# Expert blocks of 64 rows on two column halves, overflow blocks of 128, and rows scattered to their places

## The chip, the cores and the metric

One Trainium2 chip, one core. The metric is the device time of one launch in microseconds (us); everything is float32. TensorE is called PE below, VectorE DVE, ScalarE ACT, GpSimd POOL, SyncE SP.

## What is computed

One decoder layer for a prompt of 512 tokens and 8 x 4 sample tokens, 544 tokens of width 1024 in all: norm and modulation, a mixing sub-layer (latent attention beside forgetting attention, with a paged cache for the sample tokens), and a mixture of experts. The change lies in the mixture alone:

```python
def hier_moe(h, lw):                       # D = 1024, 4 groups of 8 experts, D_EXPERT = 256
    t = h.reshape(-1, d)
    p_grp = softmax(t @ w_group_router + b_group_router);  g_idx = argmax(p_grp);  g_w = p_grp[g_idx]
    e_sel = (t @ w_expert_router + b_expert_router)[g_idx]
    top_w, top_i = top_k(softmax(e_sel), 2);  top_w /= sum(top_w)
    combine = g_w * top_w at the two chosen experts of the chosen group, 0 elsewhere
    for each expert e:
        act = silu(t @ w_gate[e]) * (t @ w_up[e]) * combine[:, e]
        y += act @ w_down[e]
```

Each token goes to 2 of 32 experts, so 1088 (token, expert) pairs are spread over 32 experts as the router decides. setup_inputs draws all tensors at random from a seed (0 where none is given).

## The kernel before

The program is written out by hand for five engines, with one block of code each, joined by semaphores. SP issues nearly all loads, POOL the gathers, ACT the stores of the expert outputs.

**Beginning.** SP loads w_ada in twelve pieces, then w_in in four, and behind them w_uq, w_uk and w_uv (lines 363 to 365). PE needs these three after the fourth w_in block (line 851).

**Attention.** A loop over 8 heads and samples runs to `loop_done`. Behind it SP loads the constants of the mixture (line 386), fills the eight overflow blocks of `y_rows` with constants (line 388), waits for these to land (line 389), writes zeros into a table `block_rows` (line 391), and only then loads w_o (line 392). PE multiplies by w_o (lines 1202 to 1212), normalizes and modulates, computes router logits, and transposes the rows back (lines 1223 to 1230); ACT and DVE copy them to `xn2`, and SP writes them to `h2_rows` in DRAM (line 415).

**Routing.** DVE picks the experts and, with prefix sums on PE, finds for each pair its position in its expert's block (lines 1770 to 1806). With CAP = 128 an expert's first 128 rows go to its own block, further ones to one of OVER = 8 overflow blocks. POOL scatters the token numbers into `block_rows` by ten indirect DMAs (line 523), reads the table back (line 527), and casts it (line 529).

**Expert loop.** 32 steps. POOL gathers 128 rows by their list into `hg` (line 536, two buffers). PE transposes them (`rows_T`, 8 transposes), multiplies by gate and up side by side (`gate_up`, 8 products of 512 columns), transposes the activations (`act_T`, 2), and multiplies by w_down (`down`, 4 products of 512 columns). ACT takes the silu of the gate half (line 736) and copies the output out of PSUM (line 744); DVE multiplies (line 1819) and copies the transposed rows and activations (lines 1810, 1813). PE's order in a step is gate_up(n), rows_T(n+1), down(n-1), act_T(n). SP keeps four sets of weights: expert n+4 is loaded once down(n) is done (line 421). ACT stores 128 rows of the result (line 746).

**Overflow.** Every engine reads a flag, the number of overflow blocks in use, and where it is above 0 runs all OVER blocks one after another, without any overlap between blocks (SP lines 426 to 438, POOL 539 to 547, ACT 756 to 767, PE 1309 to 1322, DVE 1837 to 1845).

**End.** POOL gathers the two result rows of each token from `y_rows` (line 556); DVE weighs, norms and adds.

Of the kernel before, what the change touches and what calls it, by code (L numbers as in the profile page):

```python
# [14 lines left out]
I32 = mybir.dt.int32  # L15
U32 = mybir.dt.uint32
# [22 lines left out]
CAP = P  # L39
KB = -(-TOK // CAP)  # L40
NCOL = EXP * KB
OVER = 2 * TOK // CAP
# [61 lines left out]
def moe_constants():  # L104

    p = np.arange(P)
    tab = {}
    tab["token"] = np.arange(NT)[None, :] * P + p[:, None]
    tab["first_row"] = np.tile(CAP * np.arange(EXP), (P, 1))
    tab["first_block"] = np.tile(KB * np.arange(EXP), (P, 1))  # L110
    k, e = 1 + p // EXP, p % EXP
    tab["over_block"] = (KB * e + k)[:, None]
    tab["over_expert"] = e[:, None]
    tab["zeros"] = np.zeros((P, NCOL))
    return side_by_side(tab)
# [26 lines left out]
def layer(nc, a, o, cst, where, h2_rows, block_rows, y_rows, cst2, where2):  # L142
# [3 lines left out]
    with ExitStack() as ctx:  # L146
# [146 lines left out]
        act_s, act_u = sb(F, plus(EW, 4096)), sb(F, plus(EW, 4352))  # L293
        actT = split(sb(2 * P, plus(EW, 4608)), b=P)
        hgT = split(sb(KD * P, HT0), b=P)
        ysb = [sb(D, plus(HT0, D)), sb(D, plus(HT0, 2 * D))]
# [6 lines left out]
        tabf = qflat[:, 960:960 + NCOL]  # L303
        tabi = qflat[:, 960 + NCOL:960 + 2 * NCOL].bitcast(U32)
# [3 lines left out]
        placef = split(krT4[:, 0:4 * NT], b=NT)  # L308
        placei = split(krT4[:, 20:20 + 4 * NT], b=NT).bitcast(U32)
        wsel = split(krT4[:, 40:40 + 2 * NT], b=NT)  # L310
        over = krT4[:, 64:64 + P]
        overT, rank, osel = krT4[:, 304:304 + P], krT4[:, 193:194], krT4[:, 280:280 + 2 * OVER]
        ybase = [krT4[:, 432 + EXP * q:432 + EXP * (q + 1)] for q in range(2)]
        olistf = krT4[:, 204:204 + 2 * OVER + 1]
        olisti = krT4[:, 224:224 + 2 * OVER + 1].bitcast(I32)
        ocolf = krT4[:, 250:251]
        ocoli = krT4[:, 251:252].bitcast(U32)
# [3 lines left out]
        y_blocks = y_rows.rearrange("(c p) n -> c p n", p=CAP)  # L321
# [10 lines left out]
        def _(sp):  # L332
# [20 lines left out]
            for i in range(4):  # L353
# [58 lines left out]
            for t in range(NT):  # L412
                sp.wait_ge(sem("h2_a"), t + 1)
                sp.wait_ge(sem("h2_d"), t + 1)
                sp.dma_start(h2_rows[t * P:t * P + rows[t], :], xn2[t % 2][0:rows[t], :]).then_inc(sem(f"h2_out{t % 2}"), 16)
# [9 lines left out]
            flag = sp.value_load(olisti[0:1, 2 * OVER:2 * OVER + 1], min_val=0, max_val=OVER)  # L425
            with sp.If(flag > 0):
                sp.wait_ge(sem("down"), EXP)
                for m in range(OVER):
                    if m:
                        sp.wait_ge(sem("down"), EXP + m)  # L430
                    c = sp.value_load(olisti[0:1, m:m + 1], min_val=0, max_val=NCOL - 1)
                    e = sp.value_load(olisti[0:1, OVER + m:OVER + m + 1], min_val=0, max_val=EXP - 1)
                    load_expert(e, 0, sem("ew_in0"))
                    sp.dma_start(ocolf, block_rows[:, bass.ds(c, 1)], allow_slow_non_contiguous=True).then_inc(sem("ocol_in"), 16)
                    sp.wait_ge(sem("y_taken"), EXP + 2 * m + 2)
# [11 lines left out]
        def _(pool):  # L447
            pool.memset(x[:, PT, :], 0.0).then_inc(sem("x_zeroed"), 1)
            ptab = idx[:, NB * (NC + 1):NB * (NC + 1) + NB].bitcast(I32)
# [65 lines left out]
            pool.wait_ge(sem("const2_in"), 16)  # L515
# [3 lines left out]
            pool.wait_ge(sem("table_zero"), 16)  # L519
            flat_table = block_rows.rearrange("p (n o) -> (p n) o", o=1)  # L520
            for t in range(NT):
                for j in range(2):
                    pool.indirect_dma_start(out=flat_table, in_=C2["token"][0:rows[t], t:t + 1], in_offset=None,  # L523
# [3 lines left out]
            pool.dma_start(tabf, block_rows).then_inc(sem("table_in"), 16)  # L527
            pool.wait_ge(sem("table_in"), 16)
            pool.tensor_copy(tabi, tabf).then_inc(sem("placei"), 1)
            pool.wait_ge(sem("placei"), 2)  # L530
            pool.wait_ge(sem("h2_out0"), 48)
            pool.wait_ge(sem("h2_out1"), 32)
# [5 lines left out]
            flag = pool.value_load(olisti[0:1, 2 * OVER:2 * OVER + 1], min_val=0, max_val=OVER)  # L538
            with pool.If(flag > 0):
                pool.wait_ge(sem("h_ps"), EXP)  # L540
                for m in range(OVER):
# [1364 lines left out]
```

## Time and profile before

| | |
|---|---|
| median of 3 runs | 1781.99 us (1771.97 to 1782.39) |
| the profiled execution: its time, its span | 1779.94 us, 1778.0 us |
| PE busy | 1454.5 us (82%) |
| DVE, ACT, POOL busy | 524.6, 318.4, 205.7 us |
| mean granted clock of PE | 0.888 of full |
| moved by DMA | 353.25 MB, 199 GB/s over the span |

A line of the timeline gives the start, the duration, the engine, the line in kernel.py (779 is the helper for every matrix product, 782 that for every transpose), output and input with their shape, and a count. An fp32 product stands as two records: `x16` over 512 columns are the 8 products of one gate_up. `128*64` would be a stationary matrix of 128 rows and 64 columns. In square brackets stand the idle time before and what ended it. "PEld" is PE's weight load, "SPq" the issue of a DMA on SP. The granted clock is given as a share of full speed: 1.00 is 2.4 GHz, 0.50 is 1.2 GHz.

### The profile page before, as it was taken

To read this page: it belongs to the slowest core of one execution; us is meant where nothing else is said; L and a number is where in the kernel's file an instruction comes from. 1 tells how busy PE (TensorE), PEld (TensorE's weight loads), DVE (VectorE), ACT (ScalarE), POOL (GpSimd) and SP (SyncE) were. 2 spreads that over 40 slices of the span, in tenths; PEclk is the share of its full clock that TensorE was granted. 3 is DMA by queue.
4 is the path that set the end of the run, shared out by engine and by line. 5 is a ranking of instruction groups with operands and counts; after the bars stand their busy time and mean duration, and the time that the engine had idled before them with its cause. 6 is when DMAs were issued, how large, how long until landed. Compare 5 with 4: busy or idle time off the path is not lost.

```text
span 1778.0 us, 27384 instructions
## 1 busy us (share of the span) xinstructions
PE 1454.5 (82%) x10745; PEld 819.6 (46%) x10745; DVE 524.6 (30%) x1252; ACT 318.4 (18%) x665; POOL 205.7 (12%) x231
## 2 busy tenths in 40 slices
PE   5979996498887979799887979869625999999980
PEld 1234333265555656566565656623622444444430
DVE  0030004433343434333343434311351111111115
ACT  2010001022222213132222313200300111111111
POOL 1000000112112111211211121000002000000002
PEclk8989997799898979897898979989657999999995
DMA  9852001275646454654646554490041999999934
GB/s 289 313 188 77 0 3 56 77 270 200 241 149 229 160 210 149 246 190 153 247 164 213 181 206 167 158 326 0 30 163 61 352 369 364 373 365 368 366 134 138
DMA packets 138375, 353.25 MB, mean 199 GB/s; under 512 B 13286, under 2 KB 80950, under 8 KB 120723
## 3 DMA queue, kind: packets, MB, share of 16 engines
q0 software_dynamic: 27472, 177.58, 28.0%
q1 hardware_dynamic: 106188, 157.25, 25.8%
q10 hardware_dynamic: 4608, 16.78, 2.3%
q8 instruction: 94, 1.54, 0.3%
q14 instruction: 13, 0.11, 0.0%
HBM read 323.47 MB, written 28.11 MB: 198 GB/s over the span
## 4 chain that ended last, share of the span: by engine, by line
PE 69%; issue 16%; DVE 8%; ACT 3%; DMA 3%; POOL 1%; SPq 1%; DVEq 0%; ACTq 0%; POOLq 0%
PE ps L779 53%; PE ps L782 16%; DMA region<-in_w_ada_dram 1%; DVE region L1569 1%; DVE ps L1565 1%; DMA region<-y_rows,region 1%; DVE region L1664 1%; ACT region L657 1%; DVE region L1612 1%; ACT region L649 0%; POOL block_rows L523 0%; DMA region<-in_cache_fox_k_dram,region 0%; DVE region L1628 0%; DVE region L1536 0%; DVE region L1470 0%
## 5 line engine op out<-in xcount | busy, mean ns | idle before, releaser
L779 PE MATMUL ps<-region 128*32 128x128 f32 (+11 forms) x8444 | 1143.5, 349 | 113.8 <-ACT region L657 19.2
L779 PEld LDWEIGHTS ps<-region 128*32 128x32 f32 (+5 forms) x8444 | 550.0, 135 | 614.2 <-issue 525.9
L782 PE MATMUL ps<-region 128*128 128x128 f32 (+3 forms) x2301 | 386.9, 300 | 162.1 <-issue 43.5
L782 PEld LDWEIGHTS ps<-region 128*128 128x128 f32 (+3 forms) x2301 | 277.8, 153 | 294.8 <-issue 203.1
L1536 DVE COPY region<-ps 128x512 f32<-128x512 f32 x128 | 88.6, 692 | 188.6 <-PE ps L782 188.6
L625 ACT ACTIVATE region<-ps 128x512 f32<-128x512 f32 x128 | 76.5, 597 | 171.2 <-PE ps L782 171.1
L480 POOL DMA_INDIRECT region<-in_cache_fox_v_dram,region x64 | 59.9, 936 | 340.7 <-PE ps L779 242.9
L480 POOL DMA_INDIRECT region<-in_cache_fox_k_dram,region x64 | 59.9, 937 | 274.7 <-PE ps L782 181.2
L1819 DVE TENSOR_TENSOR region<-region,ps 128x256 f32<-128x256 f32 x32 | 13.5, 422 | 222.3 <-ACT region L736 222.3
L649 ACT ACTIVATE region<-ps,region 128x128 f32<-128x128 f32 (+3 forms) x64 | 33.7, 527 | 205.8 <-DVE region L1570 114.2
L480 POOL DMA_INDIRECT region<-h_rows,region x32 | 30.0, 938 | 305.9 <-PE ps L782 305.1
L736 ACT ACTIVATE region<-ps 128x256 f32<-128x256 f32 x32 | 12.3, 383 | 254.7 <-PE ps L779 254.7
L744 ACT ACTIVATE region<-ps 128x1024 f32<-128x1024 f32 x32 | 32.8, 1023 | 126.4 <-PE ps L779 126.4
L1810 DVE COPY region<-ps 128x1024 f32<-128x1024 f32 x32 | 39.2, 1225 | 25.0 <-PE ps L782 23.9
L1392 DVE COPY region<-ps 128x512 f32<-128x512 f32 (+2 forms) x10 | 6.7, 671 | 129.5 <-PE ps L779 129.5
L625 ACT ACT_TABLE_LOAD x8 | 10.3, 1283 | 187.8 <-PE ps L782 187.8
L1583 DVE RECIPROCAL region<-region 128x1 f32<-128x1 f32 x64 | 10.5, 164 | 98.5 <-PE ps L779 98.5
L1565 DVE TENSOR_TENSOR ps<-ps,region 128x128 f32<-128x128 f32 x64 | 19.2, 300 | 57.8 <-PE ps L779 55.7
L1813 DVE COPY region<-ps 128x256 f32<-128x256 f32 x32 | 13.6, 425 | 75.7 <-PE ps L782 75.7
L1344 DVE TENSOR_TENSOR region<-ps,region 9x512 f32<-9x512 f32 x12 | 8.2, 680 | 93.6 <-PE ps L779 93.6
L480 POOL DMA_INDIRECT region<-in_cache_fox_logf_dram,region x8 | 7.7, 965 | 227.8 <-DVEq L1496 225.7
L630 ACT ACTIVATE region<-ps 128x512 f32<-128x512 f32 x32 | 19.1, 597 | 57.7 <-PE ps L782 57.7
(226 smaller groups left out, 543.4 us busy)
## 6 DMA issues: line engine op xcount, KB each, us to landing
region<-in_w_gate_dram SPq DMA_DIRECT2D x32, 1024.0 KB, 8.9
region<-in_w_up_dram SPq DMA_DIRECT2D x32, 1024.0 KB, 11.5
region<-in_w_down_dram SPq DMA_DIRECT2D x32, 1024.0 KB, 14.5
region<-in_w_ada_dram SPq DMA_DIRECT2D x12, 2048.0 KB, 8.0
y_rows<-region ACTq DMA_DIRECT2D x32, 512.0 KB, 7.8
region<-in_w_in_dram SPq DMA_DIRECT2D x3, 2048.0 KB, 7.9
region<-in_x_prompt_dram SPq DMA_DIRECT2D x2, 2048.0 KB, 16.9
y_rows<-region SPq DMA_DIRECT2D x8, 512.0 KB
```

The costliest lines, as they stand in the source:

```text
L480: pool.indirect_dma_start(out=dst, out_offset=None, in_=rows_, in_offset=bass.IndirectOffsetOnAxis(ap=index, axis=0)).then_inc(done, 16)
L625: act.activation(kTs[:, (c % 2) * CJ + j % CJ, :], tb, ACT.Copy).then_inc(*took(("k", j)))
L630: act.activation(latTs[c % 2], tb, ACT.Copy).then_inc(*took(("lat", c)))
L649: act.activation(Pp[i % 2][:, 0:n], bank(i % 2, n), ACT.Exp, bias=nm[:, i:i + 1], scale=MLA_SCALE if i % 2 == KIND_M else 1.0, accum_out=p ...
L657: act.activation(ptp[m % 2][:, 0:n], tb[:, 0:n], ACT.Copy).then_inc(*took(("pt", m)))
L744: act.activation(ysb[q % 2], ps[:, 2048:3072], ACT.Copy).then_inc(sem("y_taken"), 1)
L779: return pe.matmul(out, l, r, start=start, stop=stop, skip_group_check=True)
L782: return pe.transpose(out, in_, ident[0:in_.shape[0], 0:in_.shape[0]])
L1536: cp(kTs[:, (c % 2) * CJ + j % CJ, :], tb).then_inc(*took(("k", j)))
L1565: nxt(tt(sc[:, qb * P:n], sc[:, qb * P:n], C["causal"], ALU.add))
L1569: nxt(dve.tensor_reduce(nm[:, i:i + 1], sc, AX.X, ALU.max, negate=True))
L1810: return cp(hgT.rearrange("p k n -> p (k n)"), ps[:, 0:D])
```

## The change

- An expert's own block is CAP = 64 rows. Overflow blocks are OB = 128 rows, KB - 1 = 4 of them at most per expert, OVER = 2 * 544 // 65 = 16 in all (8 before).
- A row is laid out as two halves of 512 columns: half 0 of 64 rows on partitions 0 to 63, half 1 on partitions 64 to 127. rows_T is 4 transposes in place of 8.
- gate_up writes the gate part to PSUM partitions 0 to 63 and the up part to partitions 64 to 127, with two products of 256 columns each on a stationary 128 x 64; down does the same with the two halves of its 1024 output columns.
- ACT copies gate and up to `gu_s`, PE transposes both together, ACT takes the silu and DVE the product on the transposed side.
- The rows are no longer kept in `h2_rows` and gathered by a list: five tiles `h2r` keep them in SBUF, and POOL scatters whole rows to their places in `hs_rows` by ten indirect DMAs. Loads of a block are then two direct DMAs of 64 x 512. The table and its reading back go.
- `hs_rows` (4096 rows of 1024) is filled with zeros by eight DMAs near the beginning, ahead of w_uq, w_uk and w_uv on SP. The fills of `y_rows` and of the table ahead of w_o go.
- The overflow code does its blocks of 128 rows as two halves of 64, thus 2 * OVER = 32 steps.

```diff
-CAP = P
-KB = -(-TOK // CAP)
-OVER = 2 * TOK // CAP
+CAP = 64
+OB = 128
+KB = 1 - (CAP - TOK) // OB
+OVER = 2 * TOK // (CAP + 1)
+YROWS = EXP * CAP + OVER * OB
...
+            sp.wait_ge(sem("zeroed"), 1)
+            for q in range(8):
+                sp.dma_start(hs_rows.rearrange("(p c) (h n) -> p (c h) n", p=P, h=2)[:, 8 * q:8 * q + 8, :],
+                             zero.unsqueeze(1).broadcast_to([P, 8, 512])).then_inc(sem("hs_zero"), 16)
             sp.wait_ge(sem("modT"), 1)
             sp.dma_start(wuq[:, :, :], ...
...
             sp.dma_start(moe_tab, cst2).then_inc(sem("const2_in"), 16)
-            for m in range(OVER):
-                sp.dma_start(y_blocks[EXP + m], ctab[:, 0:D]).then_inc(sem("c_in"), 16)
-            sp.wait_ge(sem("c_in"), 32 + 16 * OVER)
-            sp.wait_ge(sem("const2_in"), 16)
-            sp.dma_start(block_rows, C2["zeros"]).then_inc(sem("table_zero"), 16)
             sp.dma_start(wo[:, :, :], ...
...
-            for t in range(NT):
-                sp.wait_ge(sem("h2_a"), t + 1)
-                sp.wait_ge(sem("h2_d"), t + 1)
-                sp.dma_start(h2_rows[t * P:t * P + rows[t], :], ...
...
             with sp.If(flag > 0):
                 sp.wait_ge(sem("down"), EXP)
                 for m in range(OVER):
                     if m:
-                        sp.wait_ge(sem("down"), EXP + m)
+                        sp.wait_ge(sem("down"), EXP + 2 * m)
...
                     load_expert(e, 0, sem("ew_in0"))
...
-                    sp.dma_start(y_blocks[EXP + m], ysb[0]).then_inc(sem("y_out0"), 16)
-                    sp.wait_ge(sem("y_out0"), 8 * EXP + 16 * (m + 1))
+                    for half in range(2):
+                        n = 2 * m + half
+                        sp.wait_ge(sem("y_taken"), EXP + n + 1)
+                        for h in range(2):
+                            sp.dma_start(y_blocks[EXP + n, h], ysb[0][64 * h:64 * h + 64, :]).then_inc(sem("y_out0"), 16)
+                        sp.wait_ge(sem("y_out0"), 16 * EXP + 32 * (n + 1))
...
             for t in range(NT):
                 for j in range(2):
-                    pool.indirect_dma_start(out=flat_table, in_=C2["token"][0:rows[t], t:t + 1], ...
+                    pool.indirect_dma_start(out=hs_rows, in_=h2r[t][0:rows[t], :], in_offset=None,
                                             out_offset=bass.IndirectOffsetOnAxis(ap=placei[0:rows[t], j, t:t + 1], axis=0)
...
-                gather(hg[n % 2], h2_rows, tabi[:, KB * n:KB * n + 1], sem(f"hg_in{n % 2}"))
+                for h in range(2):
+                    pool.dma_start(hg[n % 2][CAP * h:CAP * h + CAP, 0:512], h_blocks[n, h]).then_inc(sem(f"hg_in{n % 2}"), 16)
...
             def gate_up(q):
                 for k in range(KD):
-                    l = mm(bank(2), hgT[:, k, :], wgu[q][:, k, :], k == 0, k == KD - 1)
+                    mm(bank(2)[0:CAP, 0:F], hgT[:, k, :], wgu[q][:, k, 0:F], k == 0, k == KD - 1)
+                    l = mm(bank(2)[CAP:2 * CAP, 0:F], hgT[:, k, :], wgu[q][:, k, F:2 * F], k == 0, k == KD - 1)
...
             def down(q):
-                for half in range(2):
-                    for k in range(2):
-                        l = mm(bank(4 + half), actT[:, k, :], wdn[q][:, k, half * 512:half * 512 + 512], k == 0, k == 1)
+                for k in range(2):
+                    for half in range(2):
+                        l = mm(bank(4)[CAP * half:CAP * half + CAP, :], actT[:, k, :], wdn[q][:, k, half * 512:half * 512 + 512], k == 0, k == 1)
...
-                then(ts(over[:, (k - 1) * EXP:k * EXP], cnt_ps[:, NT, :], -1.0 - CAP * k, None, ALU.is_le))
+                then(ts(over[:, (k - 1) * EXP:k * EXP], cnt_ps[:, NT, :], -1.0 - CAP - OB * (k - 1), None, ALU.is_le))
...
-                then(tt(both[:, :, :], both[:, :, :], scr32[:, :, :], ALU.add))
...
-            then(ts(place[:, :, :], place[:, :, :], float(NCOL), None, ALU.mult))
-            then(stt(place[:, :, :], both[:, :, :], 1.0 - CAP * NCOL, place[:, :, :], ALU.mult, ALU.add))
-            then(tt(place[:, :, :], place[:, :, :], eb, ALU.add))
             for j in range(2):
-                for kind, v in enumerate((place, yplace)):
-                    then(tt(scr32[:, :, :], pick[j][:, :, :], v[:, :, :], ALU.mult))
-                    then(dve.tensor_reduce(placef[:, 2 * kind + j, :], scr32[:, :, :], AX.X, ALU.add))
+                then(tt(scr32[:, :, :], pick[j][:, :, :], yplace[:, :, :], ALU.mult))
+                then(dve.tensor_reduce(placef[:, j, :], scr32[:, :, :], AX.X, ALU.add))
```

## Rows read from the trace of the kernel before

**Rows 1.** Busy time by stretch: window, then PE, PEld, DVE, ACT, POOL, clock, DMA, GB/s
```profile
1400.00:1500.00 100.00, 100.00 (x301) 48.88 (x300) 18.33 (x27) 12.61 (x18) 8.17 (x9) 1.00 1.03 368
```

**Rows 2.** Timeline of PE in one step of the expert loop
```profile
1384.04 1.04 PE L782 MATMUL ps<-region 128*128 128x128 f32 x8
1384.92 3.60 PE L779 MATMUL ps<-region 128*128 128x512 f32 x8
1388.35 0.38 PE L782 MATMUL ps<-region 128*128 128x128 f32 x2
1388.57 7.03 PE L779 MATMUL ps<-region 128*128 128x512 f32 x16
```

**Rows 3.** DMA issues of the whole span: count, KB each, median us to landing
```profile
region<-in_w_gate_dram SPq DMA_DIRECT2D x32, 1024.0 KB, 8.9
...
y_rows<-region ACTq DMA_DIRECT2D x32, 512.0 KB, 7.8
```

**Rows 4.** The load of expert 2: SP's first issue, and w_down's time to landing
```profile
1291.43 0.42 SPq L407 DMA_DIRECT2D region<-in_w_gate_dram  x1
1293.56 0.87 SPq L407 DMA_DIRECT2D region<-in_w_down_dram  x1
...
region<-in_w_down_dram SPq DMA_DIRECT2D x1, 1024.0 KB, 10.3
```

**Rows 5.** Timeline of PE: 16 attention products on stationary 128 x 32 in four column groups
```profile
1130.98 1.08 PE L779 MATMUL ps<-region 128*32 128x128 f32 x32
```

**Rows 6.** Timeline of SP and PE from the end of attention to w_o
```profile
1148.15 8.12 SPq L388 DMA_DIRECT2D y_rows<-region  x8
1160.93 0.43 SPq L392 DMA_DIRECT2D region<-in_w_o_dram  x1
1173.82 70.55 PE L779 MATMUL ps<-region 128*128 128x512 f32 x160 [15.27 <-DMA region<-in_w_o_dram]
```

**Rows 7.** Timeline of DVE in the routing
```profile
1317.80 0.33 DVE L1792 TENSOR_TENSOR region<-region 128x160 f32<-128x160 f32 x1
...
1326.29 0.32 DVE L1802 TENSOR_TENSOR region<-region 128x160 f32<-128x160 f32 x1
```

**Rows 8.** Timeline of POOL and PE: scatter, table read, and first rows
```profile
1330.50 1.05 POOL L523 DMA_INDIRECT block_rows<-region  x1 [0.46 <-issue]
...
1341.98 0.86 POOL L523 DMA_INDIRECT block_rows<-region  x1 [0.30 <-issue]
1344.22 0.60 POOL L527 DMA_DIRECT2D region<-block_rows  x1 [1.39 <-DMA block_rows<-region]
...
1351.54 1.94 PE L782 MATMUL ps<-region 128*128 128x128 f32 x8 [25.49 <-DMA region<-h_rows,region]
```

**Rows 9.** PE's first gate_up after a pause, and the stretch in which the clock rose
```profile
1354.89 8.53 PE L779 MATMUL ps<-region 128*128 128x512 f32 x16 [1.41 <-DVE region L1810]
...
1357.00:1358.00 1.00, 1.00 (x2) 0.35 (x2) 0.00 (x0) 0.00 (x0) 0.00 (x0) 0.61 0.21 82
```

**Rows 10.** Timeline of ACT and DVE, and the page's groups of PSUM copies (busy, mean ns)
```profile
1384.24 0.38 ACT L736 ACTIVATE region<-ps 128x256 f32<-128x256 f32 x1 [6.06 <-PE ps L779]
...
L1536 DVE COPY region<-ps 128x512 f32<-128x512 f32 x128 | 88.6, 692 | 188.6 <-PE ps L782 188.6
L625 ACT ACTIVATE region<-ps 128x512 f32<-128x512 f32 x128 | 76.5, 597 | 171.2 <-PE ps L782 171.1
```

**Rows 11.** ACT's stores of expert outputs, line 746: time to landing
```profile
DMA to landing us min/median/max: 2.6/7.8/8.7
```

**Rows 12.** Timeline of PE and POOL at the end of the expert loop
```profile
1719.43 3.67 PE L779 MATMUL ps<-region 128*128 128x512 f32 x8 [1.07 <-ACT region L744]
...
1729.76 0.94 POOL L480 DMA_INDIRECT region<-y_rows,region  x1 [47.16 <-DMA y_rows<-region]
```

**Rows 13.** Timeline of SP and PE around the load of w_uk
```profile
160.19 0.58 SPq L363 DMA_DIRECT2D region<-in_w_uq_dram  x1
...
264.81 1.03 PE L782 MATMUL ps<-region 128*64 128x128 f32 x8
```

More of the change, by code:

```diff
@@ L139, with layer @@
               + [(kind, i + (kind == "pt")) for i in range(3, 7) for kind in ("po", "pt")] + [("po", 7), "of", "om"])
-def layer(nc, a, o, cst, where, h2_rows, block_rows, y_rows, cst2, where2):
+def layer(nc, a, o, cst, where, hs_rows, y_rows, cst2, where2):
     U = Units(LOOP_UNITS)
@@ L292, in layer @@
         hg = [sb(D, plus(EW, 2048)), sb(D, plus(EW, 3072))]
[L293 to L296, printed above, removed]
+        gu_s, act_s = sb(F, plus(EW, 4096)), split(sb(2 * CAP, plus(EW, 4352)), b=CAP)
+        actT = split(sb(2 * CAP, plus(EW, 4480)), b=CAP)
+        hgT = split(sb(KD * CAP, HT0), b=CAP)
+        ysb = [sb(512, plus(HT0, D)), sb(512, plus(HT0, D + 512))]
+        h2r = [sb(D, plus(ZF0, 6144)), hg[0], hg[1], xn2[0], xn2[1]]
+        zero = sb(512, plus(SCR, 20480))
         pair = [[sb(D, plus(ZF0, D * (2 * q + j))) for j in range(2)] for q in range(2)]
@@ L555, in _ @@
                 for j in range(2):
-                    gather(pair[t % 2][j][0:rows[t], :], y_rows, placei[0:rows[t], 2 + j, t:t + 1], sem(f"pair_in{t % 2}"))
+                    gather(pair[t % 2][j][0:rows[t], :], y_rows, placei[0:rows[t], j, t:t + 1], sem(f"pair_in{t % 2}"))
         @block.scalar
@@ L756, in _ @@
             with act.If(flag > 0):
-                act.wait_ge(sem("y_out1"), 16 * (EXP // 2))
-                act.wait_ge(sem("y_out0"), 16 * (EXP // 2))
-                for m in range(OVER):
-                    act.wait_ge(sem("gu"), EXP + m + 1)
-                    act.activation(act_s, bank(2, F), ACT.Silu).then_inc(sem("silu"), 1)
-                    act.wait_ge(sem("down"), EXP + m + 1)
-                    if m:
-                        act.wait_ge(sem("y_out0"), 8 * EXP + 16 * m)
-                    for half in range(2):
-                        act.activation(ysb[0][:, half * 512:half * 512 + 512], bank(4 + half), ACT.Copy).then_inc(sem("y_taken"), 1)
+                act.wait_ge(sem("y_out1"), 32 * (EXP // 2))
@@ new lines, in _ @@
+                act.wait_ge(sem("y_out0"), 32 * (EXP // 2))
+                for n in range(2 * OVER):
+                    act.wait_ge(sem("gu"), EXP + n + 1)
+                    act.activation(gu_s, bank(2, F), ACT.Copy).then_inc(sem("gu_taken"), 1)
+                    act.wait_ge(sem("a_ps"), EXP + n + 1)
+                    act.activation(act_s[:, :, :], split(bank(3, 2 * P), b=P)[:, :, 0:CAP], ACT.Silu).then_inc(sem("silu"), 1)
+                    act.wait_ge(sem("down"), EXP + n + 1)
+                    if n:
+                        act.wait_ge(sem("y_out0"), 16 * EXP + 32 * n)
+                    act.activation(ysb[0], bank(4), ACT.Copy).then_inc(sem("y_taken"), 1)
@@ L1288, in step @@
                 pe.wait_ge(sem("h_taken"), n + 1)
+                if not first:
+                    pe.wait_ge(sem("gu_taken"), n)
                 gate_up(q).then_inc(sem("gu"), 1)
@@ L1293, in step @@
                     step_down(n - 1, (q - 1) % 4)
-                pe.wait_ge(sem("act_u"), n + 1)
+                pe.wait_ge(sem("gu_taken"), n + 1)
+                if not first:
+                    pe.wait_ge(sem("a_taken"), n)
                 act_T().then_inc(sem("a_ps"), 1)
@@ L1806, in _ @@
-            dve.tensor_reduce(olistf[:, 2 * OVER:2 * OVER + 1], over, AX.X, ALU.add).then_inc(sem("placed"), 1)
+            then(ts(olistf[:, 0:OVER], bank(2)[:, 0:OVER], -1.0, None, ALU.mult))
+            dve.tensor_reduce(olistf[:, OVER:OVER + 1], over, AX.X, ALU.add).then_inc(sem("placed"), 1)
             def rows_in():
-                return cp(hgT.rearrange("p k n -> p (k n)"), ps[:, 0:D])
+                return cp(hgT.rearrange("p (h j) n -> p j h n", h=2), ps[:, 0:512].rearrange("p (j h n) -> p j h n", j=4, h=2))
@@ L1812, in act_in @@
             def act_in():
-                return cp(actT.rearrange("p k n -> p (k n)"), bank(3)[:, 0:2 * P])
-            def dve_step(n, first=False, last=False):
-                dve.wait_ge(sem("silu"), n + 1)
-                if not first:
-                    dve.wait_ge(sem("a_ps"), n)
-                tt(act_u, act_s, bank(2)[:, F:2 * F], ALU.mult).then_inc(sem("act_u"), 1)
+                return tt(actT[:, :, :], act_s[:, :, :], split(bank(3, 2 * P), b=P)[:, :, CAP:2 * CAP], ALU.mult)
@@ L1820, in dve_step @@
+            def dve_step(n, last=False):
                 if not last:
+                    dve.wait_ge(sem("gu"), n + 1)
                     dve.wait_ge(sem("h_ps"), n + 2)
                     rows_in().then_inc(sem("h_taken"), 1)
-                dve.wait_ge(sem("a_ps"), n + 1)
+                dve.wait_ge(sem("silu"), n + 1)
+                if not (isinstance(n, int) and n == 0):
+                    dve.wait_ge(sem("down"), n)
                 act_in().then_inc(sem("a_taken"), 1)
@@ L1902 @@
     cst2 = nc.dram_tensor("moe_constants_dram", table2.shape, _mybir.dt.float32, kind="ExternalInput").ap()
-    layer(nc, ins, outs, cst, where, h2_rows, block_rows, y_rows, cst2, where2)
+    layer(nc, ins, outs, cst, where, hs_rows, y_rows, cst2, where2)
     r = _run(nc, [arrays], core_ids=[0])
```

160 lines of the change are left out of this document (70 added, 90 removed).

## Prediction

> **What bounds the kernel now.** First the table of busy time: PE is busy for 82% of the span and its clock is mostly granted in full, so PE is the engine to ask about, stage by stage. Then the stage that the change touches most, the expert loop. In a stretch of 100 us within it PE is busy for all of it, at clock 1.00, and the DMA engines are full as well, at 368 GB/s [rows 1]. The timeline shows why: rows_T, down, act_T and gate_up follow one another without a gap and take 11.4 us together, and no record of PE in that loop waits for anything [rows 2]. So a step is set by PE. But the transfers stand right behind it. A step moves 3 x 1.05 MB of weights, 0.52 MB of stored rows [rows 3], and 0.52 MB of gathered rows (128 x 1024 x 4 bytes): 4.19 MB, which in 11.4 us is the 368 GB/s. The third view is that of the stages in front of the loop, where PE waits: 15.3 us for w_o [rows 6] and 25.5 us for the first rows [rows 8]. The fourth is the list of DMA issues for what is not there: w_gate is loaded 32 times, once per expert [rows 3]. The overflow blocks, which would load it eight times more, did not run. Their price is in no row.
>
> **Does the overflow run now?** That decides the case, and data answer it, not the trace. I took the reference's own router on the tensors that setup_inputs draws with no seed given: the fullest expert gets 67 rows, the next ones 64, 63 and 52. With seeds 1 to 7 the fullest gets 102, 94, 70, 81, 80, 70 and 75. All lie between 65 and 128: none overflows blocks of 128, each overflows blocks of 64. The flag becomes 1 or more, and the code then runs all 16 blocks, each as two halves, whatever the flag's value.
>
> **The loop of 32 steps.** Does a product on one column half overlap with that on the other? A gate_up has 7.03 us for 16 records of 512 columns [rows 2], 0.44 each, so a record of 128 columns takes 0.11 us alone and 32 of them 3.5 us; where they go to four column groups in turn, 32 took 1.08 us [rows 5], 3.2 times faster. For two groups I take the full factor of 2: gate_up 3.5 us, down 1.8, rows_T (four of eight) 0.5, act_T 0.4, together 6.2 us of PE per step. The transfers fall only to 3.67 MB, for the weights stay: at 368 GB/s 10.0 us. So the loop becomes bound by weights, PE waiting some 4 us in each step. Bounds: 9.5 us if smaller transfers cost nothing, 11.4 if they eat the saving. The first four experts lie in SBUF beforehand in both kernels. Expert 4 is asked for when down(0) is done, 14 us after the start (rows_T, copy, two gate_up, the first one cold, and down); 28 loads at 10.0 and a landing of 2.6 [rows 11] make 297 us; the last expert's gate_up, two down, act_T and what ACT and DVE do between them add 9: 306 us. Before, it was 1351.54 to 1723.10 [rows 8, 12], 371.6 us. **Change: -66 us** (-85 to 0).
>
> **In front of it.** w_o is issued at 1160.93 because eight fills, their landing and the table's zeros stand ahead of it from 1148.15 on [rows 6]; now it goes out at that time, **-12.8 us**. (PE idled 15.3 us for w_o, so the whole shift fits into its wait.) In the routing, 13 small DVE operations go, 11 of some 0.36 us with the gap behind them [rows 7] and 2 shorter ones: **-4.4 us**. The scatter: ten indirect DMAs started 1.28 us apart, and 21.0 us after the first one PE had its rows [rows 8]. Now the ten carry 4.46 MB, 12.1 us at 368 GB/s, plus a landing of 2.6, where the last issue plus landing gives 15.0: I take 15.3; the first block's two direct DMAs (0.6 each, 0.3 in front of each [rows 8]) and landing add 3.7, so 19: **-2 us** (-4 to +2). The former waits of ACT, DVE and PE for the writes to h2_rows go at 0 to -1 us; I take nothing.
>
> **Costed at nothing:** the zero fill, 16.8 MB or 46 us at 368 GB/s, on SP ahead of w_uq, w_uk and w_uv. Those went out at 160.19 and PE needed them at 264.81 [rows 13]. They land at about 160 + 46 + 10 = 216 instead, 49 us ahead of need; w_in, issued before the fill, keeps its place. The cover is PE's three remaining w_in blocks; without it the fill would cost up to its 46 us. Loads of experts 2 and 3 now start earlier, no longer behind the row writes: hidden in both kernels. Two stores per block on ACT's queue in place of one are hidden while PE waits for weights.
>
> **The overflow, 16 blocks in a row.** SP waits until both halves' outputs have landed before it reads the next expert number and loads 3 MB into the one buffer used; so nothing of block m+1 but its row load and rows_T lies under block m. One block:
> - reading the register: no row shows one; nearest is POOL's 0.46 before its first DMA, and 1.39 after a landing [rows 8]. I take 0.5 (0 to 1.4).
> - the load: from gate's issue at 1291.43 to w_down's landing at 1293.56 + 10.3 are 12.4 us, with another expert's transfers behind it [rows 4]; three quarters of w_o's 12.9 [rows 6] are 9.7. By size, 3.15 MB / 368 GB/s + 2.6 = 11.1. I take 11.3 (9.7 to 12.4).
> - first half: PE comes out of a pause. After one, gate_up took 8.53 us instead of 7.03 and the clock rose on the way [rows 2, 9], +1.5. So gate_up 5.0, act_T 0.4, down 1.8; ACT's copy 0.38 and silu 0.38 at most, copy out 0.60 [rows 10]; DVE's product 0.4; seven hand-overs at 0.2, the gap between gate_up's end at 1384.04 and ACT's start [rows 2, 10]: 10.4 us.
> - second half: rows_T 0.5, DVE's copy 0.69 [rows 10] and two more hand-overs, but gate_up 3.5: 10.5 us. It starts only when ACT has taken the first half's output.
> - two stores of 0.4 and a landing of 2.6 [rows 11]: 3.5 us.
>
> Together 36.2 us, times 16: **+579 us**. With all terms at their low ends (clock up, hand-overs of 0.14) 31.5, or 504 us; at their high ends, the second gate_up cold too, 40.6, or 650 us.
>
> **The end.** From the last down to the gather of the pairs were 6.7 us [rows 12], now counted within the last block; 1.5 us come back since PE makes the gate rows only after the overflow: **-5 us**.
>
> **Sum:** 1778.0 - 12.8 - 4.4 - 2 - 66 - 5 + 579 = 2267 us of span, and with the 1.9 us by which the execution's time exceeds its span 2269 us. That execution, at 1779.94, lies 2 us below the median of 1781.99.
>
> **Rivals.**
> 1. The clock stays low in the overflow. PE then waits for weights for more than half of each block, and this profile shows it at 0.50 after such pauses [rows 9]. At 1.2 GHz every PE term doubles: first half 14.6 us, second 16.7, a block 46.6, in all 746 us: 2436 us. If the same holds in the main loop, a step takes 12.5 us of PE instead of 10.0, and the total is 2530. Against it: the clock rose within gate_up [rows 9]. The Trainium skill speaks for it (TensorE: Matmul & The Clock Gate, "Loop structure matters more than you think"): a loop that waits for a transfer between its products runs them cold. By that rule the sum would be this rival's, by the first gate_up [rows 9] it is mine; those rows agree as far as the start of a burst goes.
> 2. The column halves don't overlap. Then each half step costs 5.3 us more, 170 us over 32 of them, and a PE step of 11.5 us leaves the main loop no gain: 2269 + 170 + 66 = 2505 us. Against it stand the attention products [rows 5], though these are groups of 32 columns, not 64.
> 3. The other side: the overflow is skipped. It turns on one number: with no expert above 64 rows the flag is 0, and 1778.0 - 19 - 66 + 2 give 1695 us. For it speaks only that the fullest expert of the first draw is three rows over; against it, all eight draws.
>
> **How the numbers follow.** My forecast 0.73, rival 1 0.15, rival 2 0.07, rival 3 0.05. The likeliest case by itself spans 2194 (1778 with a low overflow of 504) to 2340 (650). To leave out no more than 2 in 10 the range reaches from just below that to the lower form of rival 1: 2185 to 2450. Time can be told from no change from about 1% on. Faster by over 1% is rival 3 alone, 0.05; within 1% nothing ends, 0.01 for a skipped overflow with no gain left; slower 0.94.
>
> **What would show it.** Loads of w_gate: 48 in place of 32 (32 would be rival 3). Between the last down of step 31 and the gather of pairs: some 580 us, with PE busy in about 14 of every 36 and DMA in about 9. In the main loop: steps of 10 us, PE waiting for in_w_down_dram, gate_up near 3.5 us (7 us at a clock of 1.00 is rival 2, at 0.50 rival 1). w_o's products from about 1161 on, PE's first rows near 1332. It is wrong if blocks of the overflow overlap, if the register read or the stores' landing takes many us, or if w_uk arrives after 265.

## The result, and the profile after

The changed kernel takes 2251.66 us (median of 4 runs, 2249.52 to 2256.43), the kernel before, timed beside it, 1782.19 us: a ratio of 1.265, 95% interval 1.260 to 1.269. The forecast was 2269 us.

The profiled execution spans 2248.4 us in place of 1778.0. The difference of 470.4 us by stages, each read between the same two instructions of the two timelines:

| stage | before | after | change | predicted |
|---|---|---|---|---|
| start to PE's first rows of expert 0 | 1351.5 | 1325.5 | -26.1 | -19 |
| first rows to the end of the last down | 371.6 | 324.3 | -47.3 | -66 |
| last down to the gather of the pairs | 6.7 | 547.5 | +540.8 | +572 |
| gather of the pairs to the end | 48.2 | 51.2 | +2.9 | +1.5 |

(The predicted -5 for the end is made of two parts: 6.7 us that fall away in the third stage, and 1.5 that come back in the fourth. The table sets each against its stage.)

PE's first rows and its last down in the timeline of the changed kernel:

```profile
1325.45 1.09 PE L779 MATMUL ps<-region 128*128 128x128 f32 x4 [20.78 <-DMA region<-hs_rows]
...
1646.17 3.57 PE L776 MATMUL ps<-region 128*64 128x512 f32 x8 [2.40 <-DVE region L1805]
```

The page of the changed kernel: busy time, and three of its DMA groups (count, KB each, median us to landing).

```profile
PE 1571.2 (70%) x12601; PEld 893.5 (40%) x12601; DVE 517.4 (23%) x1271; ACT 354.1 (16%) x793; POOL 241.1 (11%) x326
...
region<-in_w_gate_dram SPq DMA_DIRECT2D x48, 1024.0 KB, 11.9
...
y_rows<-region ACTq DMA_DIRECT2D x64, 128.0 KB, 6.3
y_rows<-region SPq DMA_DIRECT2D x64, 128.0 KB, 2.4
```

w_gate is loaded 48 times where it was 32 [rows 3], and SP stores 64 pieces: all 16 overflow blocks run. That alone excludes rival 3. One of these blocks in the timeline of the changed kernel, from one load to the next (some rows left out):

```profile
1720.09 0.38 SPq L402 DMA_DIRECT2D region<-in_w_gate_dram  x1
...
1731.35 5.49 PE L776 MATMUL ps<-region 128*64 128x256 f32 x32 [14.27 <-DMA region<-in_w_down_dram]
...
1736.88 0.38 ACT L757 ACTIVATE region<-ps 128x256 f32<-128x256 f32 x1 [20.50 <-PE ps L776]
...
1737.32 0.44 PE L779 MATMUL ps<-region 128*128 128x128 f32 x2 [0.47 <-ACT region L757]
1737.79 0.28 ACT L759 ACTIVATE region<-ps 128x128 f32<-128x128 f32 x1 [0.53 <-PE ps L779]
1738.10 0.29 DVE L1805 TENSOR_TENSOR region<-region,ps 128x128 f32<-128x128 f32 x1 [20.29 <-ACT region L759]
...
1738.44 1.94 PE L776 MATMUL ps<-region 128*64 128x512 f32 x8 [0.69 <-DVE region L1805]
...
1740.42 0.60 ACT L763 ACTIVATE region<-ps 128x512 f32<-128x512 f32 x1 [2.36 <-PE ps L776]
...
1742.52 3.67 PE L776 MATMUL ps<-region 128*64 128x256 f32 x32 [0.79 <-DVE region L1802]
...
1749.78 0.60 ACT L763 ACTIVATE region<-ps 128x512 f32<-128x512 f32 x1 [2.36 <-PE ps L776]
...
1754.06 0.39 SPq L402 DMA_DIRECT2D region<-in_w_gate_dram  x1
```

Read down the first column: the load takes 11.3 us (to 1731.35), the first half 9.7 (to 1741.02, when ACT's copy ends), the second 9.4 (to 1750.38), then come 3.7 for the two stores, their landing and the register, 34.0 us in all. PE waits 14.27 us for w_down, and no other engine computes while the weights are loaded. Thirty-two of these halves serve, with the tensors drawn here, the three rows by which the fullest expert exceeds 64.

In the main loop, PE at two successive steps:

```profile
1473.01 6.65 PE L776 MATMUL ps<-region 128*64 128x256 f32 x32 [5.29 <-DMA region<-in_w_down_dram]
...
1482.41 3.67 PE L776 MATMUL ps<-region 128*64 128x256 f32 x32
...
1493.67 6.56 PE L776 MATMUL ps<-region 128*64 128x256 f32 x32 [4.77 <-DMA region<-in_w_down_dram]
```

Now PE waits for weights, 5 us in every second step, where before it had no gap [rows 2]. The same stretches by busy time, clock and DMA (window, PE, PEld, DVE, ACT, POOL, granted clock, DMA share, GB/s), the last three within the first of these steps and the step behind it:

```profile
1400.00:1500.00 100.00, 71.43 (x442) 39.45 (x438) 9.12 (x19) 11.60 (x28) 9.27 (x18) 0.88 1.07 354
...
1473.01:1476.30 3.29, 3.29 (x16) 2.13 (x18) 0.00 (x0) 0.00 (x0) 0.00 (x0) 0.50 1.09 372
1476.30:1479.60 3.30, 3.30 (x19) 1.78 (x15) 0.00 (x0) 0.00 (x0) 0.00 (x0) 0.58 1.05 390
1482.41:1486.08 3.67, 3.67 (x34) 2.27 (x34) 0.29 (x1) 0.70 (x2) 0.00 (x0) 1.00 1.11 328
```

Behind its wait of 5.29 us PE ran gate_up at the lower level, 0.50 of full speed, and the clock came back near its end; the next step had 1.00. The rate is 354 GB/s where it was 368 [rows 1].

In front of the loop, PE's first product with w_o and POOL's scatter:

```profile
1156.77 71.45 PE L776 MATMUL ps<-region 128*128 128x512 f32 x160 [3.08 <-DMA region<-in_w_o_dram]
```

```profile
1306.73 1.04 POOL L516 DMA_INDIRECT hs_rows<-region  x1 [0.51 <-issue]
...
1318.13 0.86 POOL L516 DMA_INDIRECT hs_rows<-region  x1 [0.30 <-issue]
1322.01 2.18 POOL L524 DMA_DIRECT2D region<-hs_rows  x4 [3.02 <-DMA hs_rows<-region]
```

PE's wait for w_o is 3.08 us where it was 15.27 [rows 6]. From the first scatter to PE's first rows, at 1325.45, are 18.7 us where it was 21.0 [rows 8].

### The profile page after: what moved, and what is told of

The parts are those of the page before. It is cut to its first block, busy times and chain, and to the rows that moved or that the text cites. A ratio compares the mean times of both kernels' runs of the same rounds, so it can differ in the third digit from the quotient of the medians.

```text
span 2248.4 us, 31887 instructions
## 1 busy us (share of the span) xinstructions
PE 1571.2 (70%) x12601; PEld 893.5 (40%) x12601; DVE 517.4 (23%) x1271; ACT 354.1 (16%) x793; POOL 241.1 (11%) x326
## 4 chain that ended last, share of the span: by engine, by line
PE 51%; SPq 13%; issue 13%; DMA 12%; DVE 7%; ACT 4%; POOL 1%; DVEq 0%; ACTq 0%; POOLq 0%
PE ps L776 39%; PE ps L779 12%; SPq L402 11%; DMA region<-in_w_down_dram 9%; DMA y_rows<-region 2%; DMA region<-in_w_ada_dram 1%; ACT region L763 1%; DVE region L1571 1%; ACT region L757 1%; DVE ps L1567 1%; DVE region L1802 1%; DVE region L1666 0%; DVE region L1614 0%; DVE region L1805 0%; ACT region L645 0%
## 5 line engine op out<-in xcount | busy, mean ns | idle before, releaser
L776 PE MATMUL ps<-region 128*32 128x128 f32 (+12 forms) x10236 | 1226.6, 365 | 439.2 <-DMA region<-in_w_down_dram 304.8
L776 PEld LDWEIGHTS ps<-region 128*32 128x32 f32 (+8 forms) x10236 | 624.5, 137 | 934.6 <-issue 766.1
L779 PE MATMUL ps<-region 128*128 128x128 f32 (+3 forms) x2365 | 407.6, 300 | 194.4 <-issue 43.8
L1805 DVE TENSOR_TENSOR region<-region,ps 128x128 f32<-128x128 f32 x64 | 18.5, 289 | 521.6 <-ACT region L759 404.0
L1538 DVE COPY region<-ps 128x512 f32<-128x512 f32 x128 | 88.6, 692 | 183.3 <-PE ps L779 183.3
L1802 DVE COPY region<-ps 128x512 f32<-128x512 f32 x64 | 44.3, 692 | 301.1 <-PE ps L779 301.1
L613 ACT ACTIVATE region<-ps 128x512 f32<-128x512 f32 x128 | 76.5, 597 | 165.9 <-PE ps L779 165.8
L533 POOL DMA_DIRECT2D region<-hs_rows x64 | 33.0, 520 | 516.7 <-PE ps L779 516.7
L757 ACT ACTIVATE region<-ps 128x256 f32<-128x256 f32 x32 | 12.3, 383 | 410.9 <-PE ps L776 410.9
L524 POOL DMA_DIRECT2D region<-hs_rows x64 | 33.1, 522 | 260.4 <-PE ps L779 251.0
L722 ACT ACTIVATE region<-ps 128x256 f32<-128x256 f32 x32 | 12.3, 384 | 218.3 <-PE ps L776 218.3
L1585 DVE RECIPROCAL region<-region 128x1 f32<-128x1 f32 x64 | 10.5, 164 | 99.0 <-PE ps L776 99.0
L763 ACT ACTIVATE region<-ps 128x512 f32<-128x512 f32 x32 | 19.1, 597 | 75.5 <-PE ps L776 75.5
L734 ACT ACTIVATE region<-ps 128x512 f32<-128x512 f32 x32 | 19.1, 597 | 69.3 <-PE ps L776 69.3
## 6 DMA issues: line engine op xcount, KB each, us to landing
region<-in_w_up_dram SPq DMA_DIRECT2D x48, 1024.0 KB, 15.3
```

Of the source, the lines that this page charges most:

```text
L524: pool.dma_start(hg[n % 2][CAP * h:CAP * h + CAP, 0:512], h_blocks[n, h]).then_inc(sem(f"hg_in{n % 2}"), 16)
L613: act.activation(kTs[:, (c % 2) * CJ + j % CJ, :], tb, ACT.Copy).then_inc(*took(("k", j)))
L757: act.activation(gu_s, bank(2, F), ACT.Copy).then_inc(sem("gu_taken"), 1)
L763: act.activation(ysb[0], bank(4), ACT.Copy).then_inc(sem("y_taken"), 1)
L776: return pe.matmul(out, l, r, start=start, stop=stop, skip_group_check=True)
L779: return pe.transpose(out, in_, ident[0:in_.shape[0], 0:in_.shape[0]])
```

## The experiments

The questions: is the whole loss the overflow, and nothing else of the change (e2)? What is in a block (e3)? Is the pairing of the column halves what makes gate_up short (e4)? Is the main loop bound by the weights, and why at 354 GB/s (e5, e8)? What did w_o bring (e6)? And can the change be had without the loss (e1, e7, e8)? The kernels that skip overflow blocks also fill the overflow part of y_rows with zeros, by four DMAs beside the eight of hs_rows.

**e2: no overflow.** The branch is never entered, so that the rows beyond 64 of an expert are left out.

```diff
-            with sp.If(flag > 0):
+            with sp.If(flag > OVER):
```

> The changed kernel with the overflow never entered (the three rows beyond 64 of one expert are left out of the result), y_rows zeroed as in the run with used blocks. It measures what all other parts of the change bring by themselves. My theory: 547 us from the last down of step 31 to the gather of pairs become some 7, so about 1707 us (1698 to 1715), one block, 33 to 36 us, below the run with used blocks. Rival (some of the other parts' gain depends on the overflow, as the preloads do on time): above 1730 us.

Measured: 1706.57 us, a ratio of 0.958 to the kernel before (0.953 to 0.963). So the change without its overflow gains some 75 us, and the overflow is 545 us of 2252, as the third line of the table says. Apart from the four fills, which lie early, only the entry into the branch differs.

**e3: one load.** The sixteen blocks run as before, but the weights are loaded for the first alone (the others compute with these).

```diff
-                    load_expert(e, 0, sem("ew_in0"))
+                    if m == 0:
+                        load_expert(e, 0, sem("ew_in0"))
```

> The changed kernel with the weights of the overflow loaded for block 0 alone; blocks 1 to 15, which hold no rows on this draw, run with the weights that lie there. My theory (a load of 11.3 us plus 1.8 us of a cold first gate_up stand on the path of each block, and without the load PE also no longer waits for the stores): a block is two halves of 9.4 us, 18.7 in place of 34.2, so 15 x 15.5 = 232 us go: about 2020 us. Rival (the hand-overs and the stores' landing bind, the load hides behind them): less than 100 us go, above 2150 us.

Measured: 2028.12 us, 223.5 below the changed kernel, 14.9 for each of 15 loads. In the profiles the third stage fell from 547.5 to 318.0 us, 15.3 for each (and attention ended 12 us later in that of e3). PE, in the timeline of e3:

```profile
1894.72 3.67 PE L777 MATMUL ps<-region 128*64 128x256 f32 x32 [0.78 <-DVE region L1803]
...
1904.08 3.67 PE L777 MATMUL ps<-region 128*64 128x256 f32 x32 [0.78 <-DVE region L1803]
...
1913.43 3.67 PE L777 MATMUL ps<-region 128*64 128x256 f32 x32 [0.78 <-DVE region L1803]
```

A half follows a half every 9.35 us, 18.7 for a block, and no gate_up is slow. The other 15.3 of a block's 34.0 are the load (11.3) and what it brings: the wait for the stores ahead of it (3.7, no longer on the path here) and the first gate_up at a lowered clock (5.49 in place of 3.67, at a granted clock of 0.66 in place of 1.00); against these stand 1.4 us of rows_T and DVE's copy, which the load hid. Over half of a block's time remains without any load; it is the chain in which PE, ACT and DVE work one after another. Of the 9.35 us of a half, PE's products take 6.7.

**e4: halves not in turn.** gate_up does its eight products on the gate half and then its eight on the up half; down likewise.

```diff
                 for k in range(KD):
                     mm(bank(2)[0:CAP, 0:F], hgT[:, k, :], wgu[q][:, k, 0:F], ...)
-                    l = mm(bank(2)[CAP:2 * CAP, 0:F], hgT[:, k, :], wgu[q][:, k, F:2 * F], ...)
+                for k in range(KD):
+                    l = mm(bank(2)[CAP:2 * CAP, 0:F], hgT[:, k, :], wgu[q][:, k, F:2 * F], ...)
```

> The changed kernel with the two column halves no longer alternating: all eight products of gate, then all eight of up; in down first one half's products, then the other's. Same instructions, other order. My theory (two halves overlap only where neighbours in the order go to different halves): gate_up 7.0 us in place of 3.67, down 3.6 in place of 1.94; the overflow's 32 steps cost 5.0 more each, 160 us, and a main step of 11.8 us of PE takes the lead again over 10.5 of transfers, 38 us more: about 2450 us. Rival (the halves overlap in any order): within 10 us of the changed kernel, 2252 us.

Measured: 2363.89 us, 112 above the changed kernel and 86 below what the theory gave. Main loop of e4, and one second half of its overflow:

```profile
1453.92 6.29 PE L776 MATMUL ps<-region 128*64 128x256 f32 x32 [1.35 <-DMA region<-in_w_down_dram]
...
1460.72 1.94 PE L776 MATMUL ps<-region 128*64 128x512 f32 x8
...
1464.45 6.29 PE L776 MATMUL ps<-region 128*64 128x256 f32 x32 [1.41 <-DMA region<-in_w_down_dram]
...
1692.61 6.31 PE L776 MATMUL ps<-region 128*64 128x256 f32 x32 [0.78 <-DVE region L1803]
```

```profile
1400.00:1500.00 100.00, 87.07 (x443) 48.46 (x440) 9.11 (x19) 12.19 (x29) 9.28 (x18) 1.00 1.07 350
```

The pairing is what counts: the same 32 records take 6.3 us one half after the other and 3.67 in turn, both at the full clock. down did not change, 1.94 us in either order; what distinguishes its 4 products on a half from gate_up's 8 these runs don't show. In the overflow the longer gate_up stands on the path: the stage grew from 547.5 to 637.9 us, 5.6 for a block. In the main loop it cost next to nothing, 330.6 us against 324.3. There the theory went wrong: PE waited for the weights 1.4 us in each step in place of 5 in every second one, its clock stayed at 1.00, and the step was 10.5 us as before. That shows at once that weights, and not PE, set the step of the main loop. Another 9 us of the 105 between the two spans lie ahead of the loop (PE's first rows at 1334.41 against 1325.45); the end of attention moves by several us from execution to execution (next).

**e6: w_o first.** The kernel before, with w_o issued ahead of the fills of y_rows and of the table; nothing else is changed.

> The kernel before with one part of the change alone: w_o is issued ahead of the eight fills and the table's zeros. My theory: PE's 15.3 us of waiting for w_o shrink by about 12.5 us and nothing behind takes it back: 1782 becomes about 1770 us. Rival (what follows is held by the fills or the table anyway): within 3 us of the kernel before.

Measured: 1774.28 us, a ratio of 0.996 (0.993 to 0.999), 6.6 us less. In its timeline:

```profile
1151.08 0.37 SPq L386 DMA_DIRECT2D region<-moe_constants_dram  x1
1151.50 0.43 SPq L387 DMA_DIRECT2D region<-in_w_o_dram  x1
...
1165.79 71.05 PE L779 MATMUL ps<-region 128*128 128x512 f32 x160 [3.96 <-DMA region<-in_w_o_dram]
```

PE's wait fell from 15.27 to 3.96 us, and the first scatter came 7.7 us earlier (1322.82 against 1330.50 [rows 8]). Between these stand 3.4 us by which attention ended later here than in the profile of before (the constants go out at 1151.08 against 1147.73). In the changed kernel they went out at 1142.99, and in e3 and e4, which are the changed kernel up to there, at 1154.84 and 1151.62. So PE's wait gave back about 11 of the 12.5 us expected, and the median saw 7 of them; the rest these runs don't place.

**e1: the used blocks alone, each in a branch of its own.**

```diff
                 for m in range(OVER):
-                    if m:
-                        sp.wait_ge(sem("down"), EXP + 2 * m)
-                    ...
+                    with sp.If(flag > m):
+                        if m:
+                            sp.wait_ge(sem("down"), EXP + 2 * m)
+                        ...
```

> The changed kernel with the flag read as a count: block m of the overflow runs only where flag > m, so 1 of 16 runs. The part of y_rows that unused blocks no longer write is zeroed beside hs_rows, 8.4 MB more behind w_in. My theory (every block costs its 34.2 us, whatever it holds, since nothing overlaps): 15 x 34.2 = 513 us go, 2251.7 becomes about 1740 us (1732 to 1748), faster than the kernel before. Rival (the cost comes once, from entering the branches and fetching their code): it stays above 1900 us.

Measured: 1782.3 us, a ratio of 1.0005 (0.997 to 1.004): 42 us more than expected. Two things had been overlooked. The ranks run from 16 down to 1, so that with a flag of 1 the block in use is the last, not block 0: what was run is an empty block in place of the used one, which takes the same time (32.2 us from the load's issue to ACT's last copy; the used block of e7, below, takes 32.1). Most of the missing 42 us is another matter. PE and POOL in e1 behind that block:

```profile
1696.32 1.94 PE L785 MATMUL ps<-region 128*64 128x512 f32 x8 [0.69 <-DVE region L1816]
...
1707.97 1.01 POOL L478 DMA_INDIRECT region<-y_rows,region  x1 [39.09 <-SPq L436]
...
1735.91 7.72 PE L785 MATMUL ps<-region 9*128 9x512 f32 x8 [37.66 <-issue]
```

POOL gathers the pairs at 1707.97, so the results were there, and SP and POOL had left their own branches behind. PE began the gate rows 28 us later, at 1735.91, having waited for nothing that the profile shows; 15 branches whose bodies it skips stand in between, 2.5 us for each. The transfers of the last part of this time, 1722 to 1735.9, are all of one kind:

```profile
DMA packets 4, 0.07 MB, mean 5 GB/s; under 512 B 0, under 2 KB 0, under 8 KB 0
...
q8 instruction: 4, 0.07, 1.9%
```

Four packets of 16 KB, on the queue for instructions. The Trainium skill (Runtime: NRT & Kernel Launch, "Instruction fetch mechanics") says that a jump to a place beyond the instructions held ready makes the engine wait until a page is loaded. The trace agrees in kind: PE's time goes by with loads of instructions and nothing else. For which engine these loads were, and that such a load is the cost of every one of the jumps, it doesn't show.

**e5: weights in pieces of 8 KB,** on top of e1 (with the same empty block in place of the used one). Partition p takes rows 8p to 8p+7 of w_gate and w_up, which lie together in memory, in place of rows p, p+128 and so on (pieces of 1 KB), and rows 2p and 2p+1 of w_down (before, two pieces of 4 KB); the rows and the activations are permuted to match when they are copied.

```diff
-            wg = a["w_gate"].rearrange("l g e (k p) f -> (l g e) p k f", p=P)
+            wg = a["w_gate"].rearrange("l g e (p k) f -> (l g e) p (k f)", p=P)
```

> The run with used blocks, and each expert's weights laid out so that a partition holds 8 neighbouring rows of gate and of up and 2 of down: each partition's share of a matrix is one contiguous 8 KB in DRAM and in SBUF, in place of pieces of 1 KB (gate, up) and 4 KB (down). The columns of the rows and of the activations are permuted to match in copies that are there anyway. The bytes are the same. Theory A (the main loop is bound by the rate of transfers in small pieces): the rate in the loop rises from 354 to about 400 GB/s, the step falls from 10.5 to about 9.3 us, in all 30 to 40 us less than with used blocks alone: about 1703 us. Rival B (the rate is a ceiling on bytes, whatever the pieces): within 4 us of the run with used blocks.

Measured: 1755.55 us, a ratio of 0.985 (0.980 to 0.990), 26.8 below e1, where 30 to 40 were expected; the expected 1703 us rested on e1's 1740. The rate over 1400 to 1600 us is 375 GB/s, not 400. In the profiles the stretch from the first rows to the last down takes 305.4 us in place of e1's 323.4, and what follows it 121.0 in place of 121.6.

**e7: used blocks in nested branches; e8: the same with pieces of 8 KB.** The blocks are taken from the last backwards, and each further one lies within the branch of the one before it, so that one jump leaves all that remain.

```diff
                 for m in range(OVER):
+                    if m:
+                        nest.enter_context(sp.If(flag > m))
...
-                    e = sp.value_load(olisti[0:1, m:m + 1], ...)
+                    e = sp.value_load(olisti[0:1, OVER - 1 - m:OVER - m], ...)
```

> The overflow blocks that are used, and no others: the used ones are the last of the 16 (the ranks run from 16 down to 1), so the blocks are taken from the last one backwards, and each further block lies inside the branch of the one ahead of it, so that an engine leaves all that remain with one jump. Theory (a block costs its 36 us, and the time missing in the run with 16 branches in a row was spent by PE on stepping from branch to branch, some 2.4 us each): 1707 us of the kernel without overflow, 38 for one block with its stores and landing (there from the last down to the gather of the pairs 42 us in place of 3.7), 3 because PE makes the gate rows only behind it: 1748 us, the gate rows of PE within 2 us of the gather of the pairs. Rival (the 35 us of PE in front of the gate rows have another cause, such as the length of the code that is jumped over): 1782 as in the run with branches in a row, the gate rows some 28 us behind the gather.

> The kernel before this one in the list, with each partition's share of an expert's weights lying in one piece of 8 KB in memory in place of pieces of 1 KB (the column order of the rows follows). Theory (the main loop is bound by the weights' transfers, and their rate grows from 354 to 375 GB/s with the larger pieces, worth 27 us where blocks were skipped by branches in a row): 1748 - 27 = 1721 us. Rival (what was gained there was PE's time at the end, not the loop's): no more than 5 us below the kernel before this one.

Measured: e7 1741.32 us, a ratio of 0.975 (0.967 to 0.984); e8 1724.5 us, 0.965 (0.957 to 0.973); 1748 and 1721 were expected. Both run every block that is in use, and leave nothing out. PE and POOL of e7 behind the one block that runs:

```profile
1679.71 1.94 PE L792 MATMUL ps<-region 128*64 128x512 f32 x8 [0.69 <-DVE region L1825]
...
1689.14 7.72 PE L792 MATMUL ps<-region 9*128 9x512 f32 x8 [7.50 <-SPq L439]
...
1689.27 1.01 POOL L481 DMA_INDIRECT region<-y_rows,region  x1 [36.97 <-SPq L439]
```

The gate rows stand beside the gather, and PE waits for SP's stores rather than for its own branches. The code that is jumped over is as long as in e1, so it is the number of jumps that cost 30 us (37.66 against 7.50), not the distance. The medians of e1 and e7 lie 41 us apart; the other 11 these runs don't place (in the profile of e1 attention ended 17.5 us later than in that of e7, though the two do the same up to there).

The DMA of 1400 to 1600 us, three kernels in this order: before, changed, e8.

```profile
DMA packets 46193, 73.53 MB, mean 368 GB/s; under 512 B 1402, under 2 KB 37195, under 8 KB 46192
```

```profile
DMA packets 50244, 70.71 MB, mean 354 GB/s; under 512 B 2194, under 2 KB 41540, under 8 KB 50244
```

```profile
DMA packets 14242, 76.21 MB, mean 381 GB/s; under 512 B 2307, under 2 KB 2307, under 8 KB 6266
```

The rate goes with the size of a packet: 1.59 KB on average and 368 GB/s, 1.41 and 354, 5.35 and 381. The first of the three is no limit that was reached for certain: in the kernel before PE set the step [rows 2], and 368 GB/s is what that step asked for. From the first rows to the last down e7 takes 324.0 us and e8 301.2 (1333.03 to 1634.23), so 22.8 us came from the loop itself; the medians differ by 16.8. This part of the theory holds: what the larger pieces bring, in e5 as in e8, they bring in the loop, not at PE's end.

## Why the prediction was right

**What decided it held.** The overflow runs in full, and by far the largest term of the sum was its price: +579 us forecast, 16 blocks of 36.2; the trace gives 34.2 a block (from the first issue of w_gate to that of the sixteenth block, over 15), 547.5 from the last down to the gather.

```profile
1650.51 0.37 SPq L402 DMA_DIRECT2D region<-in_w_gate_dram  x1
...
2163.60 0.39 SPq L402 DMA_DIRECT2D region<-in_w_gate_dram  x1
```

**The block.** The load was taken at 11.3 us and is 11.3. The first half was taken at 10.4 and is 9.7, the second at 10.5 and is 9.4; the stores and the register at 4.0 and are 3.7. The term that was too large is the hand-over: sixteen of 0.2 us, read off a busy loop, make 3.2 of each block. In the block shown ACT starts 0.04 us after gate_up ends (1736.84 to 1736.88), PE 0.06 after ACT, DVE 0.03 after ACT. At 0.05 the sixteen are 0.8 us, and the 2.4 that are over come to about the 2.2 by which a block was too long; what PE's products had too little (1.2) and the stores, the silu and DVE's product too much (0.7) cancels in part. Of the 32 us on 16 blocks the hand-over is thus nearly all. (The terms named for a block's high end add up to 39.7 us and not to 40.6; the bounds of the range don't rest on it.)

**The clock (rival 1).** It holds for the start of a burst and not beyond: after a wait gate_up takes 5.49 us (overflow) or 6.65 (loop, at 0.50 and then 0.58), and the next one 3.67, in the loop at 1.00. The rule of the Trainium skill that loops which wait for a transfer run their products cold (TensorE: Matmul & The Clock Gate, "Loop structure matters more than you think") agrees with the first of these rows and not with the second. In the sum the first gate_up of a block stood at 5.0, the second at 3.5. In the main loop the slow products cost next to nothing while weights are awaited, as e4 shows for longer ones.

**The column halves (rival 2)** overlap when they alternate: 3.67 where 3.5 was forecast, and e4's 6.3 shows what the other case would have been.

**The main loop.** Here the forecast was off by 19 us, 306 against 324.3. That it would be bound by weights was right (e4). Wrong was the step that took the 368 GB/s of before over to the new mixture of transfers: the rate is 354. The rows now go in pieces of 2 KB where they went in 4 KB, and the pieces of 1 KB of w_gate and w_up are a larger share, so that the mean packet is smaller. That the size of the pieces of the weights moves the rate e8 shows; the share of the rows' pieces was not tested by itself. From the first reload (1341.28) to the last gate_up (1636.60) are 295.3 us in place of the 282.6 worked out, 12.7 of the 19; start and end were taken 1.8 and 4.1 too short. The last gate_up and the last down each came behind a wait, and ran at a granted clock of 0.79 and 0.52.

**In front of the loop** the sum was -19 and the trace has -26.1. 4.7 of these lie ahead of the end of attention (the constants at 1142.99 in place of 1147.73), where only the zero fill was added, and e6 shows shifts of that size between executions. w_o brought PE's wait down by 12.2 us (12.8 forecast; 11.3 in e6). The scatter and the first block took 18.7 us (19 forecast). About 7 us remain between w_o and the first scatter. The routing's 4.4 are among them: from DVE's sum of the two picks (1302.80 before, 1283.38 after) to the first scatter are 27.70 and 23.35 us. The rest is a term that the prediction took at nothing, the waits for the writes to h2_rows. DVE's five copies of the rows that PE transposes back took 7.6 us with their waits and now take 4.8; one of them before, and one after:

```profile
1286.85 0.69 DVE L1706 COPY region<-ps 128x512 f32<-128x512 f32 x1 [1.08 <-DMA h_rows<-region]
```

```profile
1268.94 0.69 DVE L1706 COPY region<-ps 128x512 f32<-128x512 f32 x1 [0.18 <-PE ps L779]
```

**The zero fill** stayed hidden: PE needs w_uk at 263.31 us, and at 264.81 before [rows 13]. **The end** took 2.9 us longer, where 1.5 were to come back, and for the reason given: PE makes the gate rows behind the overflow, 2197.11 + 7.72, and DVE waits for them, not for the pairs.

```profile
2197.11 7.72 PE L776 MATMUL ps<-region 9*128 9x512 f32 x8 [3.84 <-SPq L431]
2197.23 1.01 POOL L473 DMA_INDIRECT region<-y_rows,region  x1 [35.06 <-SPq L431]
...
2204.86 1.23 DVE L1686 COPY region<-ps 128x1024 f32<-128x1024 f32 x1 [13.59 <-PE ps L776]
```

Errors of both signs met in the sum: by the table the third stage was 31 us too dear, the loop 19 too cheap, the head 7 too dear and the end 1 too cheap. What was left are 18 us of span, little more than half of the largest single error. That the total came within 1% is thus in part luck; that the overflow decides it is not.

## What to carry to other kernels

When a block size is halved, ask first which data then leave the common path, and what the rare path costs when it is entered: here three rows too many made 16 blocks run, 545 us, seven times what the rest of the change had gained. A rare path must cost by the rows that take it: with one nested branch for each block, of which this draw uses one, the same change is 2.5% faster than before (1.6 to 3.3). And once transfers set the step, the rate read off the old loop no longer holds if the pieces change: look at packets and bytes, since pieces of 8 KB in place of 1 KB (4 KB for w_down) took 23 us off this loop.

## What was not expected of the hardware

A branch whose body is skipped cost PE about 2.5 us in e1 (15 of them in 37.66 us), with 16 KB loads on the instruction queue going on. SP and POOL went past theirs much faster: from the end of ACT's last copy to the gather are 9.1 us in e1, and 7.0 in e7, which has one jump for all. Products on the two column halves overlap in gate_up only where they alternate (3.67 against 6.29 us for the same 32 records), and in down in either order (1.94).
